# Applying the inner pre-norm roots where products leave PSUM, and multiplying by the post-norm weight while its root is made

## The edit

For the three inner norms, x is transposed unscaled out of `xres`, into PSUM banks 4 to 7, and the token's pre-norm root is applied later: as the scale of the Silu and in the product behind it (dense FFN), as the scale of the Gelu (gated MLP), and on the difference of the two logits (router). The squares of x are summed on ScalarE behind the copies of x transposed, and GpSimd makes each of these roots by itself, in two operations. In the post-norms of the first three parts, VectorE multiplies by the norm's weight while GpSimd makes the root, and one fused operation then scales and adds. The warm-up products are divided anew: 14, then 10 between the transposes of the two tiles. The first norm and the last keep their form.

```diff
+            def roots(ready, at_least, c, dst, out):
+                nonlocal n
+                for t in range(T):
+                    pool.wait_ge(ready, at_least + t + 1)
+                    g.tensor_scalar(st[:, dst + t:dst + t + 1], st[:, c + t:c + t + 1], 1.0 / D, EPS,
+                                    ALU.mult, ALU.add).then_inc(pool_chain, 1)
+                    n += 1
+                    pool.wait_ge(pool_chain, n)
+                    g.tensor_tensor(st[:, dst + t:dst + t + 1], st[:, dst + t:dst + t + 1], neg_half[:, 0:1],
+                                    ALU.pow).then_inc(out, 1)
...
             # ScalarE, pre_norm(n)
+                if n == 0:
+                    sums(lambda t: xn[:, t, :])
+                else:
+                    act.wait_ge(x_new, 2 * n)
...
                     if c % 2:
                         ins.then_inc(uh_done, 1)
+                if n:
+                    sums(lambda t: gpost[:, :] if n == 3 else xn[:, t, :])
...
-                    a.activation(sg[:, t * 256:t * 256 + 256], ps[:, 4 + t, 0:256], ACT.Silu).then_inc(sg_done, 1)
+                    a.activation(sg[:, t * 256:t * 256 + 256], ps[:, 4 + t, 0:256], ACT.Silu,
+                                 scale=st[:, 2 + t:3 + t]).then_inc(sg_done, 1)
...
             # VectorE
+            def mix_norm(n):
+                dve.wait_ge(post_in, 16 * (n + 1))
+                for t in range(T):
+                    dve.wait_ge(pss_done, 2 * n + t + 1)
+                    link(v.tensor_tensor(xn[:, t, :].rearrange("p (h n) -> p h n", h=2), ps[:, 2 * t:2 * t + 2, :],
+                                         gpost[:, :].rearrange("p (h n) -> p h n", h=2), ALU.mult))
+                    dve.wait_ge(post_root, 2 * n + t + 1)
+                    v.scalar_tensor_tensor(out=xres[:, t, :], in0=xn[:, t, :], scalar=st[:, 6 + t:7 + t],
+                                           in1=xres[:, t, :], op0=ALU.mult, op1=ALU.add).then_inc(x_new, 1)
...
-                    v.tensor_tensor(hbuf[:, t * 256:t * 256 + 256], sg[:, t * 256:t * 256 + 256],
-                                    ps[:, 4 + t, 256:512], ALU.mult).then_inc(h_done, 1)
+                    v.scalar_tensor_tensor(out=hbuf[:, t * 256:t * 256 + 256], in0=ps[:, 4 + t, 256:512],
+                                           scalar=st[:, 2 + t:3 + t], in1=sg[:, t * 256:t * 256 + 256],
+                                           op0=ALU.mult, op1=ALU.mult).then_inc(h_done, 1)
...
+            dve.wait_ge(pre_root, 6)
             v.memset(acc[:, :, :], 0.0).then_inc(acc_done, 2)
...
-            v.tensor_tensor(st[:, 40:42], col[:, 2:4], col[:, 0:2], ALU.subtract).then_inc(ex_in, 1)
+            link(v.tensor_tensor(st[:, 40:42], col[:, 2:4], col[:, 0:2], ALU.subtract))
+            v.tensor_tensor(st[:, 40:42], st[:, 40:42], st[:, 2:4], ALU.mult).then_inc(ex_in, 1)
...
             # TensorE, pre_norm(n)
-                    pe.wait_ge(xn_done, 2 * n + t + 1)
+                    if n:
+                        if t:
+                            keep_warm(10, 7, P)
+                        pe.wait_ge(x_new, 2 * (n - 1) + t + 1)
+                    else:
+                        pe.wait_ge(xn_done, t + 1)
+                    x_ = xres if n else xn
...
-            keep_warm(24)
-            pe.wait_ge(x_new, 2)
+            keep_warm(14)
             pre_norm(1)
...
-            keep_warm(4)
+            keep_warm(4, 0)
```

## What the kernel has to compute

```python
def rms_norm(x, g):
    y = x * lax.rsqrt(jnp.mean(x * x, axis=-1, keepdims=True) + EPS)
    return y * g

h = x
for layer in range(2):
    u = rms_norm(h, norm_mix_pre[layer])
    m = mixer(u)            # layer 0: NSA attention + convolution; layer 1: gelu(u @ w_in) ...
    h = h + rms_norm(m, norm_mix_post[layer])
    u = rms_norm(h, norm_ffn_pre[layer])
    f = ffn(u)              # layer 0: (silu(u @ w_gate) * (u @ w_up)) @ w_down
                            # layer 1: top 2 of 8 experts by u @ w_router, softmax of the 2 logits
    h = h + rms_norm(f, norm_ffn_post[layer])
```

## Baseline

| | before |
|---|---|
| median of three runs | 1554.54 us |
| profiled execution: time, span | 1555.07 us, 1553.2 us |
| busy: PE, VectorE, ScalarE, GpSimd | 89%, 69%, 56%, 15% |
| granted TensorE clock, mean | 0.964 |
| first inner norm: last product leaves TensorE, next product starts | 197.82 us, 208.43 us |
| third inner norm: chain at the sum of squares, router's first matmul | 484.76 us, 496.91 us |
| memory traffic in the slice of 505 to 544 us, and at its highest | 134 GB/s, 396 GB/s |

### Profiler output for the unedited kernel

One profiled execution on the slowest core, in us unless ns is written; L12 is line 12 of the kernel. 1 busy time (PEld: TensorE's weight loads), 2 busy tenths in 40 slices (PEclk: granted clock), 3 DMA queues, 4 the chain that ended last, 5 costly groups with the idle time before them and its releaser, 6 DMA issues.

```text
span 1553.2 us, 21800 instructions
## 1 busy us (share of the span) xinstructions
PE 1387.3 (89%) x6825; PEld 984.2 (63%) x6826; DVE 1066.4 (69%) x1003; ACT 862.8 (56%) x885; POOL 229.1 (15%) x176
## 2 busy tenths in 40 slices
PE   8987899999898788679998888889999999888886
PEld 8976778888777544445665444446788788444442
DVE  4898455545574777267775776876888888876775
ACT  5335444434533565346665666665777677666663
POOL 0780000000000300020000500601500600600000
PEclk9987899999999799889999999999999999999999
DMA  9731135555408499747775999999999899999993
GB/s 322 245 108 55 50 128 189 189 189 189 137 27 299 134 389 396 273 142 256 257 262 194 330 396 393 395 397 391 395 379 340 316 374 350 339 393 396 393 394 125
DMA packets 200608, 424.21 MB, mean 273 GB/s; under 512 B 9886, under 2 KB 46962, under 8 KB 200562
## 3 DMA queue, kind: packets, MB, share of 16 engines
q1 hardware_dynamic: 195732, 419.57, 74.8%
q10 hardware_dynamic: 4830, 4.00, 0.8%
HBM read 422.49 MB, written 1.05 MB: 273 GB/s over the span
## 4 chain that ended last, share of the span: by engine, by line
PE 65%; DVE 17%; ACT 9%; issue 4%; DMA 2%; ACTq 1%; DVEq 1%; POOL 0%; SPq 0%; POOLq 0%
PE ps L1580 15%; PE ps L1582 14%; PE ps L1581 14%; DVE w_lo L1007 7%; PE ps L2027 5%; ACT w_hi L555 5%; PE ps L2028 4%; DVE raw L1077 2%; DMA raw<-in_moe_w_up 2%; PE ps L1985 2%; PE ps L2096 2%; PE ps L2147 2%; PE ps L2133 2%; ACT raw L853 1%; DVE w_lo L1001 1%
## 5 line engine op out<-in xcount | busy, mean ns | idle before, releaser
L1007 DVE TENSOR_TENSOR w_lo<-raw,w_hi 128x2048 fp32r<-128x2048 f32 x266 | 599.8, 2286 | 153.5 <-ACT w_hi L555 153.4
L555 ACT ACTIVATE w_hi<-raw 128x2048 fp32r x266 | 505.1, 1914 | 113.7 <-PE ps L1582 33.1
L1580 PE MATMUL ps<-w_hi,ra 128*128 128x512 f32 (+2 forms) x704 | 277.3, 394 | 20.5 <-issue 12.0
L2027 PE MATMUL ps<-w_hi,ra 128*128 128x512 f32 x490 | 209.2, 427 | 83.4 <-DVE w_lo L1007 81.4
L1581 PE MATMUL ps<-w_lo,ra 128*128 128x512 f32 (+2 forms) x704 | 269.9, 383 | 0.0
L1582 PE MATMUL ps<-w_hi,ra 128*128 128x512 f32 (+2 forms) x704 | 269.7, 383 | 0.0
L1001 DVE TENSOR_TENSOR w_lo<-raw,w_hi 128x2048 fp32r<-128x2048 f32 x62 | 142.8, 2307 | 94.3 <-ACT w_hi L550 94.1
L2027 PEld LDWEIGHTS ps<-w_hi,ra 128*128 128x128 f32 x490 | 94.0, 192 | 179.1 <-DVE w_lo L1007 143.5
L2028 PE MATMUL ps<-w_lo,ra 128*64 128x512 f32 x490 | 195.7, 399 | 0.0
L1580 PEld LDWEIGHTS ps<-w_hi,ra 128*128 128x128 f32 (+1 forms) x704 | 131.2, 186 | 70.0 <-issue 32.2
L550 ACT ACTIVATE w_hi<-raw 128x2048 fp32r<-128x2048 f32 x62 | 118.6, 1916 | 69.7 <-PE ps L1582 68.3
(11 more groups left out here) (276 smaller groups left out, 1677.3 us busy)
## 6 DMA issues: line engine op xcount, KB each, us to landing
raw<-in_moe_w_up SPq DMA_DIRECT2D x112, 1024.0 KB, 8.5
raw<-in_moe_w_gate SPq DMA_DIRECT2D x112, 1024.0 KB, 8.5
raw<-in_moe_w_down SPq DMA_DIRECT2D x112, 1024.0 KB, 9.6
raw<-in_ffn_w_gate SPq DMA_DIRECT2D x22, 512.0 KB, 4.0
raw<-in_ffn_w_up SPq DMA_DIRECT2D x22, 512.0 KB, 4.9
raw<-in_ffn_w_down SPq DMA_DIRECT2D x11, 1024.0 KB, 4.8
raw<-in_nsa_conv_w_in SPq DMA_DIRECT2D x9, 1024.0 KB, 11.9
raw<-in_gmlp_w_in SPq DMA_DIRECT2D x8, 1024.0 KB, 5.0
```

What stands on the lines that cost most here:

```text
L555: a.activation(w_hi[:, p % PARTS, :], moe_raw(e, p, b), ACT.Copy).then_inc(hi_done, n)
L1007: v.tensor_tensor(w_lo[:, p % PARTS, :], moe_raw(e, p, b), w_hi[:, p % PARTS, :].bitcast(F32), ALU.subtract).then_inc(lo_done, n)
L1580: t_.matmul(dst, lh, rh, start=start, stop=False)
L2027: t_.matmul(dst, both, rh, start=start, stop=False)
```

## Expected

TensorE was taken to wait on a serial chain after three output products; net gains of 2.4, about 4.3 and 3.0 us sum to 9.7 us, giving 1545 us, range 1540.5 to 1551.

## Timing with the edit

The kernel needs nearly the same time, 0.27% less.

The changed kernel takes 1550.55 us in the median of 21 runs, beside 1555.17 us for the kernel before: ratio 0.9973, 95% interval 0.9963 to 0.9984. It is faster, but by 0.27%, where 0.62% (9.7 us) was forecast. The profiled executions span 1553.2 and 1550.5 us.

What follows compares the result with a forecast made beforehand.

Steps and rivals of the forecast that it cites:

- The chain of roots and scalings: First stretch, behind tile 1's sum of squares: 6.36 us becomes about 2.65 us, 3.7 us earlier; third stretch saves 3.7 again.
- only repeats warm-up products: After each of three mixer and FFN output products, TensorE does nothing else until x is normed twice, transposed and split.
- The second norm: Second stretch: the same chain, both tiles in sequence on VectorE, gets about 4.3 us shorter; two split units hide the squares.
- The squares ahead of the weight splits: Dense FFN, ScalarE: about 2.2 us of squares delay the second gate unit's split; after 0.95 us slack, 1.3 us come back.
- Router and routing: Behind the third stretch: memset waiting for the pre-norm root costs about 0.5 us, one more routing operation 0.2 us.
- The rival that the prediction named: New waits lower the clock at the FFN's or experts' start, matmuls take 0.6 us, giving 1558 us; chance of slower 0.04.
- An earlier start of the experts: Behind the router, weight transfers run at 134 GB/s, below the later 396, so the expert stream starts earlier by the 9.7 us.

## Review

### Why the prediction was wrong

**The main cause.** The change gained 4.6 us by medians (1555.17 to 1550.55 us, ratio 0.9973) where 9.7 were forecast, because in the first and the third inner norm TensorE's own warm-up products took over the end of the wait. (A stretch, below, lasts from the first warm-up product behind an output product to the first product that uses the normed x.) In the first one the new x of tile 1 was ready at 201.02 us, but TensorE transposed it from 203.52 us on, since 14 warm-up products, tile 0's transposes and 10 more warm-up products stand ahead in its order: 3.12 + 0.87 + 2.23 us. With the products cut to 6 and 6 in the first and third norm, and the rest moved to where TensorE is idle, these two stretches fell from 9.23 to 7.01 and from 10.86 to 8.64 us, and the kernel took 1545.81 us (ratio 0.995, 0.9922 to 0.9977). Its profiled execution is 7.5 us shorter than the changed kernel's, and 4.4 of that are these stretches. Against the kernel before they are then 3.8 and 3.7 us shorter, which is the 3.7 that was forecast for each.

**The chain of roots and scalings gets 3.7 us shorter: right as a chain, wrong as a gain.** The forecast had 2.65 us from the sum of squares to the new x. It measured 2.58 us: product and fused multiply-add took 1.23 and 1.28 us, and the root was done in time on GpSimd. The step that failed is the one ahead of the sum, that TensorE "only repeats warm-up products" in that wait: they were taken for filler that gives way, and their own length was never put beside the shortened chain. The profile of the kernel before had it. TensorE's timeline there, at the first norm:

```profile
197.65 5.52 PE L1587 MATMUL ps<-ident 128*128 128x128 f32 x48
```

48 records for 24 products are 0.23 us each, and the same 24 products plus tile 0's transposes are over 6 us. The old chain, 10.8 us long in all, hid them; the new one does not.

**The second norm, 4.3 us forecast, 2.2 measured.** The warm-up products end late there too, but they are not alone. With the warm-up products cut to 6 and 6 in all three norms this stretch went only from 9.24 to 9.04 us, since ScalarE issues five loads behind the new x (397.76 to 400.25 us) before it copies x transposed. These 2.5 us were not in the sum. That the loads could go elsewhere was not tried.

**The squares ahead of the weight splits cost 1.3 us: right.** TensorE waited 1.21 us for the second gate unit; with the squares behind the splits the FFN took 188.53 in place of 189.96 us. TensorE's timeline of the changed kernel:

```profile
213.31 0.47 PE L1619 MATMUL ps<-w_hi,ra 128*128 128x512 f32 x1 [1.21 <-DVE w_lo L1029]
```

The rest of its 1.75 us of growth was not forecast: the Silu with a scale took 0.47 in place of 0.38 us and the product behind it 0.48 in place of 0.42, which made the wait for the first hidden tile 0.3 us longer.

**Router and routing, +0.7 forecast, +2.0 measured.** The forecast had 0.5 us for the accumulator's memset, which now waits for the pre-norm root, and 0.2 us for one more operation. In the changed kernel the memset's wait ended nothing, since TensorE was slower still: the granted clock was 0.56 from 493.16 to 497.00 us, where the kernel before had 1.00 at its router, and the router's 24 products took 4.5 in place of 3.0 us from the first start to the last end, or 0.41 in place of 0.28 us each while it was low. With the warm-up products cut to 6 and 6 in all three norms the clock was 1.00 there, and the memset did hold up the copy of the logits, which had left TensorE at 493.38 us:

```profile
492.23 1.76 DVE L1372 MEMSET xn<- 128x2048 f32 x1 [2.62 <-POOL st L494]
...
494.05 0.17 DVE L1376 COPY raw<-ps 128x16 f32<-128x16 f32 x1
```

The copy came 0.67 us behind the logits, where the kernel before needed 0.11 us, and router and routing took 15.0 us, 1.0 more than before. So the 0.5 and the 0.2 were right, and the other 1.0 us of the changed kernel is the clock. Whether the change lowers it stays open: TensorE had been idle for 2.6 to 2.7 us ahead of the router in the kernel before, in the changed one and with 6 and 6, and with 6 and 6 and the squares moved behind the splits the clock was low again (0.62). The rival that the prediction named, a lower clock at the FFN's or the experts' start, did not come in the changed kernel: the granted clock was 1.00 at the FFN's first products, and the experts' share of the time fell by 0.9 us.

**An earlier start of the experts carries to the end: right, but only for code that lies well.** Kernels that reached the first gather (the experts' first product) between 501 and 511 us took 1041.3 to 1042.3 us from there, or 1047.4 to 1048.6 us if their expert code lay elsewhere: with 28 warm-up products (112 instructions) added in idle time and no stretch changed, the experts took 1047.6 us. The changed kernel was in the first group. Of the 9.7 us, 6.5 were missing in the stretches and 2.0 more came back behind them; the start and the experts gave 1.5, which makes the 2.7 us between the two profiled executions. The medians differ by 4.6 us; one profiled pair does not explain the 1.9 us between them. That 1550.55 us still lies inside the stated range, 1540.5 to 1551 us, is luck: the loss that brought it there was no term of the sum.

### What to carry to other kernels

Filler work on an engine has a length and a place in the order: when the chain that it hides gets shorter, lay the filler's own end beside the chain's new end, and size it again. A second chain that starts at the same event, like the loads that ScalarE issues, sets the next bound, so price all that waits for that event and not the longest path alone. When a kernel with branches gains or loses some microseconds far from the edit, look for a wait with the same instruction behind it and count the instruction packets; moving the removed instructions to idle places, not deleting them, keeps the comparison clean.

### What the runs showed of the hardware

Where TensorE branches to the code of another expert form it can stand still for 11.6 to 12.1 us with no missing data that the trace shows. Every kernel has one such wait of 11.9 to 12.1 us near 640 us. A second one, near 840 us, came or went with the place of the code alone: 112 added TensorE instructions, in time that was idle, turned 4.7 us of waiting for data into a wait of 11.6 us, with 5 instruction packets of 16 KB around it in place of 3, and the experts took 1047.6 in place of 1041.4 us. The 112 were chosen by the block of 256 instructions that the Trainium skill, page "Runtime: NRT & Kernel Launch", section "Instruction fetch mechanics", gives: 144 removed and 112 added leave the code at the same place in a block. The trace agrees, since the kernels with 144 removed and with 112 added both have the wait (11.9 and 11.6 us). Which places are good was not mapped.
